# The down products of two feed-forwards: seven block products for eight in chunks of four K tiles

### What is the reference?

```python
# first block, d_ff = 2816
f = (jax.nn.gelu(gate, approximate=True) * val) @ w_down[l]      # (1024 x 2816) @ (2816 x 1024)
h = h + rms_norm(f, ln_ffn_post[l])
...
# second block, d_ff = 4096
x = x + jnp.square(jax.nn.relu(h2 @ w_up[l])) @ w_down[l]        # (1024 x 4096) @ (4096 x 1024)
return rms_norm_2(x, final_norm)
```

### What does the change do?

The outer K tiles stay plain: tiles 0 to 3 and 20 to 21 in the first product, 0 to 5 and 30 to 31 in the second. The inner 16 and 24 K tiles are worked in chunks of four (four chunks and six). A chunk is a 2x2 block matrix product by seven block products instead of eight (Winograd's form): eight block sums of 128x1024 on VectorE (`SUMS`), then seven pairs of blocks A0,B0 to A6,B6 that are rounded on ScalarE and whose rests are made on GpSimd (all A, B3 to B6) and VectorE (B0 to B2). Each product is 24 matmuls into four banks, two groups of four banks alternate, and products 2, 4, 5 and 6 go on from what stands in their banks. After each product VectorE adds the four banks into a quadrant of `y`, in two halves. Raw and rest tiles have two sets of homes, the rounded ones a ring of 3 (first product) or 4 (second).

```diff
+DOWN1_TILES = [0, 2, 20]
+DOWN2_TILES = [0, 2, 4, 30]
...
+QUADRANT = [(0, 0), (0, 0), (0, 1), (1, 1), (1, 1), (0, 1), (1, 0)]
+SUMS = {"T1": ("B3", "B12", "B0"), "S3": ("A4", "A0", "A21"), "T2": ("B2", "B5", "B3"), "T3": ("B4", "B5", "B12"),
+        "S1": ("A3", "A21", "A6"), "S2": ("A2", "A3", "A0"), "T4": ("B6", "B1", "B2"), "S4": ("A5", "A1", "A2")}
...
+        seven1 = Seven(0, 4, 4, lambda k, half: quarter_of(a["w_down"], k, half),
+                       lambda k, half: quarter_d(act1_d, k, half), *homes1, 3, False)
+        seven2 = Seven(4, 6, 6, lambda k, half: quarter_d(act2_d, k, half),
+                       lambda k, half: quarter_of(a["w_down_2"], k, half), *homes2, 4, True)
+        def seven_banks(e, b):
+            return 4 * ((e + b) % 2)
+        def seven_load(sp, g, e):
+            j, k, raw = g.first + e, g.tile0 + 4 * e, g.raw[e % 2]
+            def load(name, of, rows, half, group):
+                sp.dma_start(raw[name][:, :, :], of(k + 2 * rows, half)).then_inc(d7_loaded[group], 16)
+            if e:
+                d7_sum.wait(sp, "S1", j - 1)
+            if e >= 2:
+                d7_pe.wait(sp, "01", j - 2)
+            load("B0", g.right, 0, 0, 0)
+            load("B12", g.right, 0, 1, 0)
+            load("A0", g.left, 0, 0, 1)
+            load("A21", g.left, 0, 1, 1)
+            if e >= 2:
+                d7_pe.wait(sp, "11", j - 2)
+            load("B1", g.right, 1, 0, 2)
+            load("A1", g.left, 1, 0, 2)
+            if e >= 2:
+                d7_pe.wait(sp, "51", j - 2)
+            load("B5", g.right, 1, 1, 3)
+            if e >= 2:
+                d7_pe.wait(sp, "61", j - 2)
+            load("A6", g.left, 1, 1, 3)
+        def seven_sums(dve, g, e, names):
+            j, raw = g.first + e, g.raw[e % 2]
+            for name in names:
+                to, left, right = SUMS[name]
+                for group in {"T1": (0,), "S3": (1,), "T2": (3,), "T3": (0, 3), "S1": (1, 3), "T4": (2,), "S4": (2,)}.get(name, ()):
+                    dve.wait_ge(d7_loaded[group], 32 * (j + 2))
+                if name in ("T2", "S2", "T4", "S4"):
+                    d7_sum.wait(dve, {"T2": "T1", "S2": "S1", "T4": "T2", "S4": "S2"}[name], j)
+                if e >= 2:
+                    d7_pe.wait(dve, f"{to[1]}1", j - 2)
+                d7_sum.done(nc.vector.tensor_tensor(raw[to][:, :, :], raw[left][:, :, :], raw[right][:, :, :],
+                                                    ALU.add if name == "S1" else ALU.subtract), name)
+        def seven_round(act, g, e, b):
+            j, at_ = g.first + e, 7 * e + b
+            if b == 0:
+                d7_sum.wait(act, "S4", j)
+            if at_ >= g.ring:
+                d7_pe.wait(act, f"{(at_ - g.ring) % 7}1", g.first + (at_ - g.ring) // 7)
+            for x in "AB":
+                d7_hi.done(nc.scalar.activation(g.high[x][at_ % g.ring][:, :, :], g.raw[e % 2][f"{x}{b}"][:, :, :], ACT.Copy),
+                           f"{x}{b}")
+        def seven_rest(eng, engine, steps, g, e, x, b):
+            j, name = g.first + e, f"{x}{b}"
+            d7_hi.wait(eng, name, j)
+            steps.done(engine.tensor_tensor(g.low[e % 2][name][:, :, :], g.raw[e % 2][name][:, :, :],
+                                            g.high[x][(7 * e + b) % g.ring][:, :, :].bitcast(F32), ALU.subtract), name)
+        def seven_lows_pool(pool, g, e):
+            for b in range(7):
+                seven_rest(pool, nc.gpsimd, d7_low, g, e, "A", b)
+                if b >= 3:
+                    seven_rest(pool, nc.gpsimd, d7_low, g, e, "B", b)
+        def seven_low_dve(dve, g, e, b):
+            seven_rest(dve, nc.vector, d7_near, g, e, "B", b)
+        def seven_products(pe, g, e):
+            j = g.first + e
+            for b in range(7):
+                slot, bank = (7 * e + b) % g.ring, seven_banks(e, b)
+                a_hi, a_lo = g.high["A"][slot], g.low[e % 2][f"A{b}"]
+                b_hi, b_lo = g.high["B"][slot], g.low[e % 2][f"B{b}"]
+                if b < 3:
+                    d7_low.wait(pe, f"A{b}", j)
+                    d7_near.wait(pe, f"B{b}", j)
+                else:
+                    d7_low.wait(pe, f"B{b}", j)
+                for h in range(2):
+                    if b >= 2:
+                        d7_add.wait(pe, f"{b - 2}{h}", j)
+                    elif e:
+                        d7_add.wait(pe, f"{b + 5}{h}", j - 1)
+                    for i in (2 * h, 2 * h + 1):
+                        cut = slice(i * P, (i + 1) * P)
+                        for kt in range(2):
+                            for k, (w, x) in enumerate(((a_hi, b_hi), (a_hi, b_lo), (a_lo, b_hi))):
+                                mm = nc.tensor.matmul(ps[:, bank + i, :], w[:, kt, cut], x[:, kt, :],
+                                                      start=PRODUCT_OPENS[b] and kt == 0 and k == 0,
+                                                      stop=kt == 1 and k == 2, skip_group_check=True)
+                    d7_pe.done(mm, f"{b}{h}")
+        def seven_adds(dve, g, e, b):
+            j, bank = g.first + e, seven_banks(e, b)
+            row, half = QUADRANT[b]
+            part = slice(half * HALF, (half + 1) * HALF)
+            before, back = {0: (1, 1), 1: (0, 0), 2: (5, 1), 3: (4, 1), 4: (3, 0), 5: (2, 0), 6: (6, 1)}[b]
+            for h in range(2):
+                d7_pe.wait(dve, f"{b}{h}", j)
+                if e or not back:
+                    d7_add.wait(dve, f"{before}{h}", j - back)
+                if g.scaled:
+                    for i in range(2 * h, 2 * h + 2):
+                        m = 4 * row + i
+                        ins = nc.vector.scalar_tensor_tensor(out=y[:, m, part], in0=ps[:, bank + i, :],
+                                                             scalar=token_s2[:, m:m + 1], in1=y[:, m, part],
+                                                             op0=ALU.mult, op1=ALU.add)
+                else:
+                    to = y[:, 4 * row + 2 * h:4 * row + 2 * h + 2, part]
+                    ins = nc.vector.tensor_tensor(to, ps[:, bank + 2 * h:bank + 2 * h + 2, :], to, ALU.add)
+                d7_add.done(ins, f"{b}{h}")
+        def seven_dve(dve, g):
+            names = list(SUMS)
+            for e in range(g.chunks):
+                for b in range(7):
+                    if e + 1 < g.chunks:
+                        if b < 4:
+                            seven_sums(dve, g, e + 1, names[2 * b:2 * b + 2])
+                        else:
+                            seven_low_dve(dve, g, e + 1, b - 4)
+                    if b:
+                        seven_adds(dve, g, e, b - 1)
+                    elif e:
+                        seven_adds(dve, g, e - 1, 6)
+            seven_adds(dve, g, g.chunks - 1, 6)
```

In the program of SyncE:

```diff
-            load_down_weights(sp, 2)
-            load_down_inputs(sp, 2, FF_TILES)
+            e1_dve.wait(sp, "c12", F1_PAIRS - 1)
+            seven_load(sp, seven1, 0)
             load_w(sp, U_FA, 0, w_cols(a["w_in_2"], FA_COL))
             load_w(sp, U_QKV2, 1, w_cols(a["w_in_2"], 0))
-            for c in range(3, DOWN1):
-                load_down_weights(sp, c)
-                load_down_inputs(sp, c, FF_TILES)
+            sp.wait_ge(down_done, 2 * KT)
+            for s in range(2):
+                sp.wait_ge(act2_stored[s], 16 * STORED1)
+            for e in range(1, seven1.chunks):
+                seven_load(sp, seven1, e)
+            load_down_weights(sp, DOWN1 - 1)
+            load_down_inputs(sp, DOWN1 - 1, FF_TILES)
             sp.wait_ge(down_done, KT * (DOWN1 - 1) + 1)
             post_norm_loads(sp, 1)
...
+            sp.wait_ge(act2_stored[0], 16 * STORED1 + 32 * (PAIRS2 // 2))
+            seven_load(sp, seven2, 0)
...
-            for c in range(2, DOWN2):
-                load_token_chunk(sp, c)
+            load_token_chunk(sp, 2)
+            sp.wait_ge(rt_turned, KT)
+            for e in range(1, seven2.chunks):
+                seven_load(sp, seven2, e)
+            load_token_chunk(sp, DOWN2 - 1)
```

In the program of TensorE:

```diff
-            for c in range(DOWN1):
-                down_products(pe, c, behind=c == DOWN1 - 1)
+            for c in range(2):
+                down_products(pe, c)
+            e1_act.wait(pe, "c21", F1_PAIRS - 1)
+            e1_dve.wait(pe, "c12", F1_PAIRS - 1)
+            pe.wait_ge(down_added, 2 * KT)
+            for e in range(seven1.chunks):
+                seven_products(pe, seven1, e)
+            d7_add.wait(pe, "51", seven1.first + seven1.chunks - 1)
+            down_products(pe, DOWN1 - 1, behind=True)
...
-            for c in range(DOWN2):
+            for c in range(3):
                 token_products(pe, c)
-                if c == 0:
+                if c == 1:
                     e7_act.wait(pe, "c21", PAIRS2 - 1)
                     e7_dve.wait(pe, "c12", PAIRS2 - 1)
-                if c < 2:
-                    for kt in range(4 * c, 4 * c + 4):
+                if c:
```

(164 more changed lines are left out.)

54 lines of the change are left out of this document (31 added, 23 removed).

### What does the profiler show before the change?

How to read it: one execution, slowest core, us unless ns; L and a number is a source line. 1 busy time by engine, 2 the same in 40 slices (tenths; PEclk the granted TensorE clock), 3 DMA queues, 4 the chain that set the end, 5 groups by cost and what they waited for, 6 DMA issues and landing times.

```text
span 3028.7 us, 47692 instructions
## 1 busy us (share of the span) xinstructions
PE 2909.7 (96%) x20002; PEld 2338.6 (77%) x20002; DVE 1822.3 (60%) x2306; ACT 1191.0 (39%) x1769; POOL 538.9 (18%) x228
## 2 busy tenths in 40 slices
PE   8999988889899999999899999999899999999999
PEld 6877777777688888888688767666688888878887
DVE  3156778741799889444885455555456655554445
ACT  4155545632645555321543343444334333221112
POOL 3310122221100000444141200000021000043342
PEclk9999999999999999999999999999899999999999
DMA  6433430002422222322444634444544333342322
GB/s 210 152 114 112 126 114 25 27 32 78 159 70 84 84 84 77 133 111 84 132 149 147 208 105 126 147 135 136 195 132 132 105 112 111 125 160 84 112 84 111
DMA packets 252247, 350.09 MB, mean 116 GB/s; under 512 B 11377, under 2 KB 187642, under 8 KB 252034
## 3 DMA queue, kind: packets, MB, share of 16 engines
q1 hardware_dynamic: 237058, 299.85, 31.0%
q10 hardware_dynamic: 14976, 47.19, 4.1%
HBM read 238.17 MB, written 108.82 MB: 115 GB/s over the span
## 4 chain that ended last, share of the span: by engine, by line
PE 87%; DVE 5%; issue 3%; DMA 2%; ACT 2%; SPq 1%; POOL 0%; DVEq 0%; ACTq 0%
PE ps L480 36%; PE ps L3159 17%; PE ps L2929 10%; PE ps L2095 5%; PE ps L664 4%; PE ps L1512 4%; PE ps L2146 2%; PE ps L2165 2%; PE ps L2123 1%; PE ps L1575 1%; PE ps L2126 1%; DMA kl<-qk_lo 1%; PE ps L1553 0%; PE ps L506 0%; PE ps L2131 0%
## 5 line engine op out<-in xcount | busy, mean ns | idle before, releaser
L446 POOL TENSOR_TENSOR wl<-wraw,wh 128x1024 fp32r<-128x1024 f32 x62 | 157.2, 2537 | 1118.0 <-ACT wh L441 1108.4
L2734 DVE SCALAR_TENSOR_TENSOR y<-ps,token_s,y 128x1024 f32<-128x1024 f32 x120 | 154.0, 1284 | 164.1 <-PE ps L480 164.0
L480 PE MATMUL ps<-xh,wh 128*128 128x512 f32 x752 | 237.9, 398 | 5.4 <-DVE yb L1318 1.4
L480 PE MATMUL ps<-xl,wh 128*128 128x512 f32 x752 | 233.7, 392 | 0.0
L480 PE MATMUL ps<-xh,wl 128*128 128x512 f32 x752 | 233.2, 391 | 0.0
L441 ACT ACTIVATE wh<-wraw 128x1024 fp32r<-128x1024 f32 x78 | 82.4, 1058 | 268.1 <-PE ps L480 206.4
L480 PEld LDWEIGHTS ps<-xh,wh 128*128 128x128 f32 x752 | 139.8, 190 | 47.2 <-issue 9.4
L2996 DVE TENSOR_TENSOR y<-ps,y 128x1024 f32<-128x1024 f32 x79 | 96.8, 1225 | 125.6 <-PE ps L480 125.6
L2795 POOL TENSOR_TENSOR d2l<-d2raw,d2h 128x2048 fp32r<-128x2048 f32 x16 | 74.0, 4624 | 520.8 <-ACT d2h L2786 520.8
L480 PEld LDWEIGHTS ps<-xl,wh 128*128 128x128 f32 x752 | 142.4, 189 | 30.3
L480 PEld LDWEIGHTS ps<-xh,wl 128*128 128x128 f32 x752 | 142.3, 189 | 30.2
(11 more groups left out here) (487 smaller groups left out, 7477.3 us busy)
## 6 DMA issues: line engine op xcount, KB each, us to landing
wraw<-in_w_in SPq DMA_DIRECT2D x48, 512.0 KB, 4.9
r_raw<-in_w_up SPq DMA_DIRECT2D x38, 512.0 KB, 3.8
residual<-src ACTq DMA_DIRECT2D x32, 512.0 KB, 5.0
w_raw<-in_w_up SPq DMA_DIRECT2D x32, 512.0 KB, 5.1
act_d<-act SPq DMA_DIRECT2D x32, 512.0 KB, 6.2
d2raw<-in_w_down SPq DMA_DIRECT2D x16, 1024.0 KB, 5.0
f2raw<-act_d SPq DMA_DIRECT2D x16, 1024.0 KB, 7.1
proj<-stage SPq DMA_DIRECT2D x30, 512.0 KB, 3.1
```

The source lines that it names most:

```text
L446: nc.gpsimd.tensor_tensor(wl[:, s, :, :], wraw[:, s, :, :], wh[:, s, :, :].bitcast(F32), ALU.subtract).then_inc(w_lo, 1)
L480: mm = nc.tensor.matmul(ps[:, bank + h, :], w, x[:, h * HALF:(h + 1) * HALF], start=start and k == 0, stop=stop and k == 2)
L2734: ins = nc.vector.scalar_tensor_tensor(out=y[:, m, :], in0=bank2(2 + m % 2), scalar=token_s2[:, m:m + 1], in1=y[:, m, :], op0=ALU.mult, op ...
```

### What were the times without the change?

| what | first down product | second down product | whole kernel |
|---|---|---|---|
| time, median of 3 runs | | | 3028.42 us |
| profiled execution, span | | | 3028.7 us |
| from the first to the last matmul start of L480 on these operands | 1223.4 to 1460.0 us | 2662.4 to 3020.9 us | |
| matmuls of 128x512 columns on L480 | 1044 | 1536 | |
| adds from PSUM on VectorE, x count, mean | L2996 x79, 1225 ns | L2734 x120, 1284 ns | |
| VectorE idle before those adds | 125.6 us | 164.1 us | |
| TensorE busy share of the span | | | 96% |
| share of TensorE in the chain that ended last | | | 87% |

### What was expected?

The prediction took TensorE to bound both down products before the change. It summed -54 + 35 + 9 + 54 + 20 = +64 us and predicted 3088 us, range 3045 to 3130, slower with chance 0.85.

### Did it help?

Slower: a run takes 3.4% more time than it did.

The changed kernel takes 3128.61 us (median of 4 runs, 3126.33 to 3134.54) against 3027.78 us: a ratio of 1.0338, 95% interval 1.0322 to 1.0354. It is slower by 101 us. Its profiled execution has a span of 3126.1 us, 97.4 us more than the one of before.

The account below looks back on a forecast made before the run.

Parts of the forecast that it names:

- the two mechanisms named in it: Down products: GpSimd's rests and VectorE's sums exclude each other (35 and 9 us); first product's ring of three delays adds (54 us).
- The step that failed: Both down products: TensorE at the full granted clock, 0.226 us per matmul, so 240 fewer matmuls give back 54 us.
- What was saved: Ten chunks of both products: 168 matmuls for 192, a chunk from 43.4 to 38.0 us, 54 us of TensorE work.
- VectorE's order with the ring of three in the first product: Next chunk's rest B0 precedes the add product 5 awaits: about 6 us, three times at three boundaries, 54 us lost.
- The clock: Both down products: matmuls priced at 0.226 us at the full granted clock; no loss to a low clock in the sum.
- The mutual waiting of VectorE and GpSimd: Rests and sums exclude each other, adds queue: about 7 us at five second-product boundaries, 3 at three of the first.
- The starts: Each product's start: VectorE waits for its second chunk's 4 MB, banks drained; about 10 us each, 20 us in all.

### Why was the prediction wrong?

The forecast was 3088 us, with 3045 to 3130. The kernel took 1.0338 times the time of the kernel before, which is 3130.7 us from the 3028.4 us that the forecast started from: a loss of 101 us where about 60 was forecast. (The forecast's own sum, +64 us, would have given 3092.) The direction and the two mechanisms named in it were borne out. The step that failed is the one that priced every matmul, in the saving and everywhere else, at 0.226 us: it took the full clock for granted, and the low clock came to 40 us.

- **What was saved, forecast 54 us.** A chunk of four K tiles has 24 matmuls less, ten chunks 240, at 0.226 us each: so it is where nothing stands in the way. With GpSimd's rests cut to 8 columns, chunks of the second product were 38.1 us apart, where four K tiles had taken 43.4.
- **VectorE's order with the ring of three in the first product, forecast 54 us.** TensorE stood still nine times in this product's chunks, three times at each of three boundaries, for 52 us in all beyond its pace. This is the main cause of the measured outcome: VectorE's program puts the rest of the next chunk, which waits for a rounded tile's slot in the ring to come free, ahead of an add that TensorE needs. With only these two exchanged in the first product the kernel took 3073.4 us, 55 of the 101 us less, although nothing in the amount of work was changed; that product alone became 52 us shorter, 38 by the stalls and 15 by the clock. The kernel was still 45 us slower than the one before. Whether a ring of four alone would do the same in this product was not run; the second product has one with the same order, and with GpSimd's rests cut short it showed no such stall.
- **The clock, forecast nothing.** The step that failed. After an idle of 5.9 us TensorE's next nine matmuls were granted 0.50 of its clock and started 0.43 us apart. Over both products this came to 40 us (23 and 17) against under 1 us before. It belongs to the stalls: the exchange of rest and add cut it from 23 to 8 us in the first product, and with GpSimd's rests cut to 8 columns as well it was 5 us there and 3 in the second.
- **The mutual waiting of VectorE and GpSimd, forecast 35 us in the second product and 9 in the first.** In the second it held: with GpSimd's rests cut to 8 columns that product took 344.5 instead of 384.8 us, 40 us less, of which some 12 are low clock. In the first it made no stall of its own, since VectorE stood idle for 7 to 10 us in each step where it waited for the ring; it only lengthened seven of the nine stalls there by 1.3 us, which are in the 52. It came forward, at about 6 to 7 us a chunk, once rest and add were exchanged (chunks 45.8 to 46.8 us apart, against 39.8 with GpSimd's rests cut as well).
- **The starts, forecast 20 us.** They cost about 27: to the two waits for the second chunk's loads (7.1 and 6.5 us) come one before the first chunk (7.2) and one in the turning of the residual (5.4). Not all of the 7.1 us is loads: with GpSimd's rests cut short it was 4.7.

Together: -54 + 52 + 40 + 27 + 27 = +92, where the second 27 is the stalls inside the chunks of the second product, without their low clock; the spans differ by 97.4 us, and 5 us are not assigned. Without the clock's 40 us that is +52, or +57 with the 5, not far under the forecast sum of +64. That it is so near is in part luck: the mutual waiting, forecast 44 us, made 27 outside the ring's stalls, and the starts made 7 more than forecast.

### What carries over to other kernels?

VectorE went through its program in order here: it stood idle for 8.5 us before a rest while an add behind it was ready. So an instruction that waits for a resource to come free should not stand ahead of one that frees what the main engine needs next: exchanging two lines was worth 55 us. Where an engine is to prepare the next chunk beside its work for this one, count its instructions with two SBUF inputs and GpSimd's together, as if one engine made them. And price a stall of TensorE at its length and, where the trace shows it, the low clock behind it: here 5.9 us of idling, with nine matmuls at 0.2 us more each, cost 7.7.

### What did the runs show of the hardware?

The low clock came behind idle times in the midst of dense work, but not behind each of the same length. In the first product of the changed kernel each of the nine stalls of 4.7 to 5.9 us at the boundaries was followed by eight to ten matmuls about 0.43 us apart. In the second, an idle time of 3.1 to 3.3 us in each of four chunks was followed by 6 to 14 such matmuls, and those of 0.4 to 1.6 us by none, but for one of 1.3 us at the first chunk's start, which was followed by ten. But with rest and add exchanged in the first product alone, the untouched second product again had five idle times of 3.1 to 3.3 us, and behind two of them the matmuls kept the full pace, behind a third they slowed only from the fourth on, while an idle of 2.7 us in the first product was followed by seven at the low one. So what a set of stalls costs is not told by their lengths alone, and what decides it stays open here.

A VectorE instruction that waits for GpSimd counts as busy from its own start: its length, 3.42 instead of 1.22 us, is the only trace of the wait. VectorE's busy share of 97% in a stretch of the second product (43.55 of 45 us) held such waiting, about 13 us per chunk: the 55 sums and rests that prepare five chunks took 130 us there, where 55 times 1.22 is 67.
